# Root means in groups of five columns and a gate bias written into PSUM, in an eight-core decoder layer

## The chip, the cores and the metric

The kernel runs on the 8 cores of one Trainium2 chip. Each core serves one prompt of 2,048 tokens and 16 running sequences of 4 tokens, with the same weights; the cores exchange nothing. The metric is the device time of one execution in microseconds, that of the slowest core. A core has TensorE (PE: matmuls into the 8 banks of PSUM), VectorE (DVE), ScalarE (ACT), GpSimd (POOL) and SyncE (SP, here only a queue of transfers).

## The reference

One layer of a hybrid decoder. Cut to what the change touches:

```python
h = rms_norm(x, norm_pre)                       # mean of squares over 1024, eps 1e-6
proj = h @ w_in                                 # u | v | g_sg | x_lru | g_lru, 1024 each
z = rms_norm(v.reshape(B, T, 4, 256), sg_norm)  # mean over each head group of 256
...                                             # spatial mix of z, RG-LRU branch, merge
x = x + rms_norm(merged @ w_out, norm_post)
x = x + jax.nn.sigmoid(x @ w_ple_gate + b_ple_gate) * (p_l @ w_ple)
```

Everything between `z` and `merged` is left as it is.

## The kernel before

The 2,112 tokens of a core lie in 17 tiles of 128 rows (the last has 64). The program has no scheduler: each engine's list of instructions is written out by hand, and semaphores join them. Three stages follow each other.

**The v stage.** For each tile, x is loaded, squared and summed (ScalarE, `square_x`, L697), turned into a reciprocal root (GpSimd, `rstd`, a product L1245 and a power of -0.5 L1247), normalised (VectorE, `norm_x`, L941) and transposed: tiles 0 to 8 by TensorE (`transposes`, L427) with a copy to SBUF by ScalarE for even tiles (L703) and by VectorE for odd ones (L947), tiles 9 to 16 by a transfer. Then v = h @ w_v is computed in 34 units (`V_UNITS`), each one PSUM bank of 512 columns, which is two head groups: `v_quarter` (L454) makes half a unit in eight matmuls of 256 columns, `v_half` (L438) a whole one in eight of 512. Two squares with sums (ScalarE, `square_v`, L712), one pair on GpSimd for the unit's two columns, and two scalings (VectorE, `norm_v`, L963) empty the bank. Six banks go round, so that unit n + 6 waits until unit n is normalised. The sums and roots lie in the small tile `smalls`, each kind in columns of its own (`sx`, `sv`); a pair on GpSimd handles one column for an x tile and two for a unit, so a tile from 8 on costs three pairs while x tiles remain. While nothing else is there to do, TensorE runs `warm` matmuls of an identity (L419).

**The middle stages** (projections, recurrence, merge) are not touched.

**The last stage.** Per tile: `out_proj` (L642, 16 matmuls of 512 columns), square with sum (L892), root, `out_scale` (L1174) and `out_sum` (L1180) on VectorE, a cast (L898), a transposing transfer, then `gate` (L661, two halves of eight matmuls), `ple` (L677, four matmuls), and on VectorE the gate's bias added from PSUM into SBUF (`gate_bias_add`, L1188, two halves), tanh on ScalarE in place (L904), product with `ple` (L1195) and the sum that is the output (L1201). TensorE's list is `ple`, `gate` of tile t, `out_proj` of tile t + 4, four tiles ahead; the gate has one pair of banks for most tiles. ScalarE takes `square_o(t + 4)` ahead of `tanh_g(t)`, VectorE `out_scale(t + 3)` and the bias ahead of `out_sum(t + 3)` and the products.

## Time and profile before

| | |
|---|---|
| median of 3 runs | 714.07 us (713.66 to 714.1) |
| the profiled execution | 713.62 us |
| its span, slowest core | 712.6 us (cores 710.5 to 712.6) |
| PE busy | 690.7 us, 97% |
| DVE busy | 463.2 us, 65% |
| ACT busy | 338.2 us, 47% |
| POOL busy | 117.4 us, 16% |

Times count from the span's start. Busy TensorE is time with a matmul in flight, so its 97% says little of single stages; the lists of waits name the instruction that sat idle and what released it. A matmul's row includes its drain: eight in a row end later than eight times their spacing. "issue" is idle time for which the profile shows no reason.

### The profile page before, as it was taken

To read this page: it belongs to the slowest core of one execution; us is meant where nothing else is said; L and a number is where in the kernel's file an instruction comes from. 1 tells how busy PE (TensorE), PEld (TensorE's weight loads), DVE (VectorE), ACT (ScalarE), POOL (GpSimd) and SP (SyncE) were. 2 spreads that over 40 slices of the span, in tenths; PEclk is the share of its full clock that TensorE was granted. 3 is DMA by queue.
4 is the path that set the end of the run, shared out by engine and by line. 5 is a ranking of instruction groups with operands and counts; after the bars stand their busy time and mean duration, and the time that the engine had idled before them with its cause. 6 is when DMAs were issued, how large, how long until landed. Compare 5 with 4: busy or idle time off the path is not lost.

```text
span 712.6 us, 10476 instructions; the slowest of 8 cores (710.5 to 712.6 us)
## 1 busy us (share of the span) xinstructions
PE 690.7 (97%) x3864; PEld 336.4 (47%) x3864; DVE 463.2 (65%) x565; ACT 338.2 (47%) x533; POOL 117.4 (16%) x230
## 2 busy tenths in 40 slices
PE   5998899999999999999999999999999999999995
PEld 3673344444444444444444444444444444444442
DVE  2575785789898898989993321412413266877878
ACT  4676435867768586776863112021021134334342
POOL 4588841010100101010111010010110111001000
PEclk9999999999999999999999999999999999999999
DMA  8994364130303123030357230330312697667543
GB/s 191 258 247 83 66 92 72 29 60 1 60 1 60 17 43 59 3 60 1 60 78 200 37 60 1 60 56 4 60 14 46 104 192 177 165 173 180 139 127 112
DMA packets 46500, 61.40 MB, mean 86 GB/s; under 512 B 28017, under 2 KB 28337, under 8 KB 46066
## 3 DMA queue, kind: packets, MB, share of 16 engines
q0 software_dynamic: 12240, 25.20, 22.6%
q1 hardware_dynamic: 34210, 35.53, 18.9%
q8 instruction: 32, 0.52, 0.3%
q14 instruction: 18, 0.15, 0.1%
HBM read 69.91 MB, written 9.72 MB: 112 GB/s over the span
## 4 chain that ended last, share of the span: by engine, by line
PE 83%; DVE 6%; POOL 4%; issue 3%; DMA 2%; ACT 2%; POOLq 0%; DVEq 0%; ACTq 0%
PE psA L472 58%; PE psA L642 8%; PE psA L661 6%; PE psA L438 2%; POOL smalls L1247 2%; PE psA L480 2%; PE psA L506 2%; POOL smalls L1245 2%; DMA ring<-wst 2%; PE psA L677 2%; PE psA L454 2%; DVE mg L1027 1%; DVE ylru L1201 1%; PE psA L494 1%; DVE ylru L1195 1%
## 5 line engine op out<-in xcount | busy, mean ns | idle before, releaser
L472 PE MATMUL psA<-hT,ring 128*128 128x512 bf16 x1536 | 339.4, 379 | 0.5 <-DVE mg L1056 0.5
L472 PEld LDWEIGHTS psA<-hT,ring 128*128 128x128 bf16 x1536 | 148.6, 98 | 177.5 <-issue 1.2
L1237 POOL DMA_DIRECT2D ring<-wst x80 | 43.0, 551 | 422.4 <-PE psA L518 214.0
L854 ACT ACTIVATE S<-psA,hb 128x1024 f32<-128x1024 f32 x16 | 17.8, 1115 | 119.7 <-PE psA L472 116.4
L1027 DVE SCALAR_TENSOR_TENSOR mg<-mg,pv 128x1024 f32<-128x1024 f32 x48 | 61.6, 1283 | 6.2 <-ACT mg L772 5.1
L661 PE MATMUL psA<-hT,zy 128*128 128x512 bf16 (+1 forms) x272 | 61.5, 379 | 0.0
L642 PE MATMUL psA<-ring,mg 128*128 128x512 bf16 (+1 forms) x272 | 61.2, 379 | 0.3 <-DVE zy L1174 0.3
L892 ACT ACTIVATE ylru<-psA 128x1024 bf16<-128x1024 f32 (+1 forms) x17 | 17.4, 1024 | 84.3 <-PE psA L642 84.3
L472 PE MATMUL psA<-zy,ring 128*128 128x512 bf16 x256 | 56.7, 379 | 0.1
L472 PE MATMUL psA<-ylru,ring 128*128 128x512 bf16 x256 | 56.6, 379 | 0.0
L1150 DVE SCALAR_TENSOR_TENSOR tsg<-tsg,psA 128x128 f32<-128x128 f32 x8 | 2.3, 288 | 82.4 <-PE psA L480 82.3
L1245 POOL TENSOR_SCALAR smalls<-smalls 128x1 f32<-128x1 f32 (+3 forms) x68 | 26.5, 390 | 131.3 <-ACT ylru L892 113.3
L438 PE MATMUL psA<-ring,hT 128*128 128x512 bf16 (+1 forms) x176 | 39.7, 379 | 4.9 <-DVE zy L963 4.6
L1247 POOL TENSOR_TENSOR smalls<-smalls,nhalf 128x1 f32<-128x1 f32 (+3 forms) x68 | 42.5, 625 | 10.4 <-POOL smalls L1245 0.5
L1126 DVE SCALAR_TENSOR_TENSOR S<-S,psA 128x1024 f32<-128x1024 f32 x16 | 19.4, 1220 | 35.8 <-PE psA L472 35.8
L642 PEld LDWEIGHTS psA<-ring,mg 128*128 128x128 bf16 (+1 forms) x272 | 26.6, 98 | 32.7 <-issue 1.5
L661 PEld LDWEIGHTS psA<-hT,zy 128*128 128x128 bf16 (+1 forms) x272 | 26.7, 99 | 32.1 <-issue 0.4
L472 PEld LDWEIGHTS psA<-ylru,ring 128*128 128x128 bf16 x256 | 25.0, 98 | 30.0
L1195 DVE SCALAR_TENSOR_TENSOR ylru<-ylru,psA 128x512 f32<-128x512 f32 (+1 forms) x34 | 21.9, 683 | 25.1 <-ACT ylru L904 25.0
L963 DVE TENSOR_SCALAR zy<-psA,smalls 128x256 bf16<-128x256 f32 (+1 forms) x68 | 29.7, 478 | 13.0 <-POOL smalls L1247 13.0
L472 PEld LDWEIGHTS psA<-zy,ring 128*128 128x128 bf16 x256 | 24.4, 98 | 28.6 <-issue 0.5
L1065 DVE TENSOR_TENSOR_SCAN S<-S 128x1024 f32<-128x1024 f32 x16 | 37.2, 2322 | 0.6
(124 smaller groups left out, 843.6 us busy)
## 6 DMA issues: line engine op xcount, KB each, us to landing
ring<-wst POOLq DMA_DIRECT2D x80, 256.0 KB, 6.6
yout<-ylru SPq DMA_DIRECT2D x16, 512.0 KB, 4.9
hT<-xin SPq DMA_DIRECT2D x15, 512.0 KB, 4.9
ylru<-xin SPq DMA_DIRECT2D x8, 512.0 KB, 15.9
mg<-xin SPq DMA_DIRECT2D x8, 512.0 KB, 15.9
hT<-wpg POOLq DMA_DIRECT2D x2, 1024.0 KB, 19.5
S<-pin POOLq DMA_DIRECT2D x1, 1056.0 KB, 10.5
wab<-wabx POOLq DMA_DIRECT2D x1, 512.0 KB, 5.4
```

Source lines behind the costliest of these rows:

```text
L438: i = mm(psA[0:n, b, :].rearrange("p (s t) -> p s t", s=4), lhsT=hT[:, k, t * 128:t * 128 + n], rhs=ring[:, 2 * q:2 * q + 4, k, :], start= ...
L472: m = mm(psA[:, BANKS[key][h], :], lhsT=ring[:, i % NRING, k, :], rhs=src[:, k, c0:c0 + 512], start=(k == 0), stop=(k == KC - 1))
L642: i = mm(psA[0:n, BANKS[("O", t % 2)][hf], :].rearrange("p (s t) -> p s t", s=4), lhsT=mg[:, k, t * 128:t * 128 + n], rhs=ring[:, o0 + 4 * ...
L661: i = mm(psA[0:n, g_banks(t)[hf], :].rearrange("p (s t) -> p s t", s=4), lhsT=x1T(t)[:, k, 0:n], rhs=wg[:, 4 * hf:4 * hf + 4, k, :], start ...
L963: i = tsc(out=zy[0:n, 2 * q:2 * q + 2, t * 128:(t + 1) * 128], in0=src, scalar1=rs, scalar2=None, op0=ALU.mult)
L1027: i = stt(out=xc(u), in0=xlb(u)[:, j:j + 1024], scalar=CW(j, c), in1=xc(u), op0=ALU.mult, op1=ALU.add)
L1065: ve.tensor_tensor_scan(out=wb(u), data0=ab(u), data1=bt(u), initial=init, op0=ALU.mult, op1=ALU.add)._wait_ge(dve_bt, u + 1).then_inc(dve ...
L1126: stt(out=ta(v), in0=ta(v), scalar=1.0, in1=pair(("bA", v)), op0=ALU.add, op1=ALU.mult)._wait_ge(pe_bA, v + 1).then_inc(dve_t1, 1)
L1195: stt(out=tgt(t)[0:n, cs], in0=tgt(t)[0:n, cs], scalar=1.0, in1=psA[0:n, p_banks(t)[hf], :], op0=ALU.add, op1=ALU.mult)._wait_ge(pe_P, 2 * ...
L1237: ge.dma_start(out=ring[:, i % NRING].rearrange("p k n -> p (k n)"), in_=wst[i]).then_inc(d_r[i % NRING], 16)
L1245: ge.tensor_scalar(out=mean, in0=smalls[0:n, c0:c0 + w], scalar1=1.0 / width, scalar2=eps, op0=ALU.mult, op1=ALU.add).then_inc(pool_ms, 1)
L1247: ge.tensor_tensor(out=smalls[0:n, c0 + 2 * w:c0 + 3 * w], in0=mean, in1=nhalf[0:n, 0:w], op=ALU.pow).then_inc(done, 1)
```

## The change

1. **Groups of roots.** `S_GROUPS` lists 25 groups: from tile 8 on, the two units of a tile and the x tile five ahead are one group of five columns (15 of `smalls`, which hold sums, means and roots; eight groups in turn). GpSimd has one pair of instructions for a group, with `nhalf` five columns wide. So that one factor serves both kinds, x is squared with scale 0.5 and its mean is taken over 256. The semaphores of x and v become one (`act_ss`, `pool_rs`), and a group waits for the squares of all its members. The lists of ScalarE and VectorE are put into that order. The last four units are groups of their own.
2. **The start.** TensorE transposes tile 1 ahead of unit 0, then runs 16 `warm` matmuls (in bank 3 instead of 7), and makes unit 0 in one go; unit 1 is split around the transposes of tile 3.
3. **The gate's bias.** `gate_bias_add` goes. ScalarE writes the bias into the gate's banks (`seed_g`) as soon as the tile before has been read from them, the gate's matmuls accumulate onto it (`start=False`), and tanh reads PSUM. `tanh_g(t)` now stands ahead of `square_o(t + 4)`.

```diff
+S_GROUPS = [((), 0), ((), 1), ((), 2), ((), 3), ((), 4), ((0,), 5), ((1,), 6), ((2, 3), 7), ((4, 5), 8), ((6, 7), 9), ((8, 9), 10),
+            ((10, 11), 11), ((12, 13), 12), ((14, 15), None)]
+S_GROUPS += [((2 * t, 2 * t + 1), t + 5 if t + 5 < NT else None) for t in range(8, NT - 2)]
+S_GROUPS += [((no,), None) for no in range(NV - 4, NV)]
...
-            v_quarter(0, 0)
             transposes(1)
-            v_quarter(0, 1)
+            warm(16)
+            v_pair(0)
             transposes(2)
+            v_quarter(1, 0)
             transposes(3)
-            v_pair(1)
+            v_quarter(1, 1)
             v_pair(2)
...
                 for hf in range(2):
                     if t == 0:
                         te.wait_ge(d_wg[hf], 16)
-                    elif t < 14:
-                        te.wait_ge(dve_gb, 2 * t - 1 + hf)
...
+                    te.wait_ge(act_seed, 2 * t + 1 + hf)
                     for k in range(KC):
                         i = mm(psA[0:n, g_banks(t)[hf], :].rearrange("p (s t) -> p s t", s=4), lhsT=x1T(t)[:, k, 0:n], rhs=wg[:, 4 * hf:4 * hf + 4, k, :],
-                               start=(k == 0), stop=(k == KC - 1))
+                               start=False, stop=(k == KC - 1), skip_group_check=True)
...
+            def seed_g(t, hf):
+
+                if t == 0:
+                    for old in BEFORE[("G", 0)]:
+                        se.wait_ge({"bA": dve_t1, "bB": dve_t2}[old[0]], old[1] + 1)
+                    se.wait_ge(d_bg, 16)
+                elif t == 14:
+                    se.wait_ge(dve_x1s, 16)
+                elif t < 14:
+                    se.wait_ge(act_tgt, 2 * t - 1 + hf)
+                else:
+                    se.wait_ge(act_tgt, 2 * t - 3 + hf)
+                act(out=psA[:, g_banks(t)[hf], :], in_=bg[:, hf * 512:(hf + 1) * 512], func=AF.Copy).then_inc(act_seed, 1)
+
             def tanh_g(t):
                 n = rows(t)
+                if t >= 2:
+                    se.wait_ge(dve_y, 2 * t - 2)
                 for hf in range(2):
-                    g = tgt(t)[0:n, hf * 512:(hf + 1) * 512]
-                    act(out=g, in_=g, func=AF.Tanh, scale=0.5)._wait_ge(dve_gb, 2 * t + hf + 1).then_inc(act_tgt, 1)
-
+                    act(out=tgt(t)[0:n, hf * 512:(hf + 1) * 512], in_=psA[0:n, g_banks(t)[hf], :], func=AF.Tanh,
+                        scale=0.5)._wait_ge(pe_G, 2 * t + hf + 1).then_inc(act_tgt, 1)
+                    if t + 1 < NT:
+                        seed_g(t + 1, hf)
...
             for t in range(NT):
+                tanh_g(t)
                 if t + 4 < NT:
                     square_o(t + 4)
-                tanh_g(t)
                 if t + 3 < NT:
                     cast_x1(t + 3)
...
             for t in range(8, NT):
                 if t + 5 < NT:
                     norm_x(t + 5)
-                norm_v(2 * t - 1)
                 norm_v(2 * t)
+                norm_v(2 * t + 1)
...
-                tt(out=tgt(t)[0:n, cs], in0=psA[0:n, g_banks(t)[hf], :], in1=bg[0:n, cs], op=ALU.add)._wait_ge(pe_G, 2 * t + hf + 1).then_inc(dve_gb, 1)
...
-            def rstd(done, before, no, c0, w, n, width, eps):
+            def rstd(done, before, no, c0, n, width, eps, w=1, stride=1):
...
+            def rstd_group(g):
+                vs, x = S_GROUPS[g]
+                c0 = v_column(vs[0]) if vs else 4
+                n = rows(V_UNITS[vs[0]][0][0] if vs else x)
+                rstd(pool_rs, act_ss, squares_upto(g), scol(g) + c0, n, 256, EPS, w=2 * len(vs) + (x is not None), stride=5)
```

Where instructions move, first GpSimd in the v stage, tile 8 (units 16 and 17, x of tile 13). Before (L1245 is the product, L1247 the root, `128x1` an x tile, `128x2` a unit, `ring<-wst` a load of weights):

```order
L1245 TENSOR_SCALAR smalls<-smalls 128x1 [waits act_ssx]
L1247 TENSOR_TENSOR smalls<-smalls,nhalf 128x1 [waits pool_ms]
L1245 TENSOR_SCALAR smalls<-smalls 128x2 [waits act_ssv]
L1247 TENSOR_TENSOR smalls<-smalls,nhalf 128x2 [waits pool_ms]
L1245 TENSOR_SCALAR smalls<-smalls 128x2 [waits act_ssv]
L1247 TENSOR_TENSOR smalls<-smalls,nhalf 128x2 [waits pool_ms]
L1237 DMA ring<-wst 128x1024
```

and with the change, tiles 8 and 9 (L1268 the product, L1270 the root):

```order
L1268 TENSOR_SCALAR smalls<-smalls 128x5 [waits act_ss]
L1270 TENSOR_TENSOR smalls<-smalls,nhalf 128x5 [waits pool_ms]
L1260 DMA ring<-wst 128x1024
L1268 TENSOR_SCALAR smalls<-smalls 128x5 [waits act_ss]
L1270 TENSOR_TENSOR smalls<-smalls,nhalf 128x5 [waits pool_ms]
L1260 DMA ring<-wst 128x1024
```

Six instructions of a tile have become two, which wait for all of its squares.

Then TensorE at the start, from the first transposes on. Before (L427 transposes, L419 warming, L454 half a unit; `hT` is the transposed h, `ring` the weights):

```order
L427 MATMUL psA<-ident,ylru 128x128 x8
L419 MATMUL psA<-ident 128x128 x8
L454 MATMUL psA<-ring,hT 128x256 x8
L427 MATMUL psA<-ident,ylru 128x128 x8
L454 MATMUL psA<-ring,hT 128x256 x8
L427 MATMUL psA<-ident,ylru 128x128 x16
L454 MATMUL psA<-ring,hT 128x256 x32
```

and with the change (L442, L434 and L469 in the same parts):

```order
L442 MATMUL psA<-ident,ylru 128x128 x8
L434 MATMUL psA<-ident 128x128 x8
L442 MATMUL psA<-ident,ylru 128x128 x8
L434 MATMUL psA<-ident 128x128 x16
L469 MATMUL psA<-ring,hT 128x256 x16
L442 MATMUL psA<-ident,ylru 128x128 x8
L469 MATMUL psA<-ring,hT 128x256 x8
L442 MATMUL psA<-ident,ylru 128x128 x8
L469 MATMUL psA<-ring,hT 128x256 x24
```

The second transposes and 16 warming matmuls now stand ahead of the first use of weights, and unit 1 is cut in two by the fourth transposes.

Last, ScalarE in the last stage, one turn of its loop. Before (L892 square, L904 tanh, L898 cast):

```order
L892 ACTIVATE ylru,smalls<-psA 128x1024 [waits pe_o,act_sso]
L904 ACTIVATE ylru<-ylru 128x512 [waits dve_gb] x2
L898 ACTIVATE zy<-zy 128x1024 [waits d_x1T0,dve_x1]
L892 ACTIVATE ylru,smalls<-psA 128x1024 [waits pe_o,act_sso]
L904 ACTIVATE ylru<-ylru 128x512 [waits dve_gb] x2
```

and with the change (L930 tanh, L923 the bias into PSUM, L903 square, L909 cast):

```order
L930 ACTIVATE ylru<-psA 128x512 [waits dve_y,pe_G]
L923 ACTIVATE psA<-usb 128x512 [waits act_tgt]
L930 ACTIVATE ylru<-psA 128x512 [waits pe_G]
L923 ACTIVATE psA<-usb 128x512 [waits act_tgt]
L903 ACTIVATE ylru,smalls<-psA 128x1024 [waits pe_o,act_sso]
L909 ACTIVATE zy<-zy 128x1024 [waits d_x1T0,dve_x1]
```

The tanh waits for TensorE instead of VectorE, stands ahead of the square of the tile four on, and each half is followed by the bias for the next tile.

## Rows read from the trace of the kernel before

**Rows 1.** The list of cores: span and granted clock of the slowest.

```profile
core 1: 712.6 us, clock 0.998
```

**Rows 2.** TensorE's waits, whole span: in total, times, longest.

```profile
PE psA L438 <- DVE zy L963: 4.6, 5, 1.3
...
PE psA L677 <- DVE ylru L1195: 0.8, 1, 0.8
```

**Rows 3.** Busy times: stretch, PE, PEld, DVE, ACT, POOL, clock, DMA share, GB/s.

```profile
60.00:90.00 30.00, 25.40 (x115) 10.75 (x114) 19.92 (x40) 14.00 (x62) 25.27 (x46) 1.00 0.43 75
...
628.83:636.60 7.77, 7.77 (x38) 3.53 (x37) 6.01 (x9) 3.10 (x5) 0.74 (x2) 1.00 0.64 170
```

**Rows 4.** Groups of GpSimd instructions up to 95 us: count, busy, mean ns, idle before.

```profile
L1247 POOL TENSOR_TENSOR smalls<-smalls,nhalf 128x2 f32<-128x2 f32 x32 | 22.4, 699 | 4.7
...
L1247 POOL TENSOR_TENSOR smalls<-smalls,nhalf 128x1 f32<-128x1 f32 x16 | 8.9, 555 | 2.7 <-POOL smalls L1245 0.5
...
L1245 POOL TENSOR_SCALAR smalls<-smalls 128x1 f32<-128x1 f32 x16 | 3.0, 190 | 15.1 <-ACT S L697 14.2
```

**Rows 5.** Timeline of the v stage, about one tile: start, duration, instruction, idle before.

```profile
53.28 7.07 PE L438 MATMUL psA<-ring,hT 128*128 128x512 bf16 x32
...
61.17 1.05 ACT L697 ACTIVATE S<-mg 128x1024 bf16<-128x1024 f32 x1
61.45 1.28 DVE L941 SCALAR_TENSOR_TENSOR ylru<-mg,smalls,ylru 128x1024 bf16<-128x1024 f32 x1 [1.12 <-POOL smalls L1247]
61.50 1.28 POOL L1245 TENSOR_SCALAR smalls<-smalls 128x2 f32<-128x2 f32 x1
...
62.56 0.38 ACT L712 ACTIVATE S<-psA 128x256 bf16<-128x256 f32 x1 [0.24 <-PE psA L438]
62.65 0.87 DVE L963 TENSOR_SCALAR zy<-psA,smalls 128x256 bf16<-128x256 f32 x2
...
63.20 0.20 ACT L712 ACTIVATION_READ_ACCUMULATOR S<-psA 128x1 f32 x1
...
63.66 3.61 PE L438 MATMUL psA<-ring,hT 128*128 128x512 bf16 x16 [1.20 <-DVE zy L963]
...
66.31 1.28 DVE L941 SCALAR_TENSOR_TENSOR ylru<-mg,smalls,ylru 128x1024 bf16<-128x1024 f32 x1 [1.70 <-POOL smalls L1247]
```

**Rows 6.** Timeline of the start, slowest core.

```profile
11.27 1.28 DVE L941 SCALAR_TENSOR_TENSOR ylru<-ylru,smalls,psA 128x1024 bf16<-128x1024 f32 x1 [0.81 <-POOL smalls L1247]
...
15.70 1.87 PE L454 MATMUL psA<-ring,hT 128*128 128x256 bf16 x8 [3.23 <-DMA ring<-wst]
...
17.36 1.06 PE L427 MATMUL psA<-ident,ylru 128*128 128x128 bf16 x8
...
19.29 1.87 PE L454 MATMUL psA<-ring,hT 128*128 128x256 bf16 x8 [0.88 <-DVE hT L947]
...
22.05 1.02 ACT L703 ACTIVATE hT<-psA 128x1024 bf16<-128x1024 bf16 x1 [4.58 <-PE psA L427]
22.90 0.69 DVE L947 COPY hT<-psA 128x1024 bf16<-128x1024 bf16 x1 [2.56 <-PE psA L427]
...
23.22 4.07 PE L454 MATMUL psA<-ring,hT 128*128 128x256 bf16 x32 [0.35 <-ACT hT L703]
...
27.57 1.91 PE L454 MATMUL psA<-ring,hT 128*128 128x256 bf16 x16
```

**Rows 7.** Timeline of TensorE at the start, core 0.

```profile
18.44 1.03 PE L454 MATMUL psA<-ring,hT 128*128 128x256 bf16 x8 [0.88 <-DVE hT L947]
```

**Rows 8.** Timeline of the end.

```profile
702.53 3.62 PE L661 MATMUL psA<-hT,zy 128*64 128x512 bf16 x16
...
705.49 1.37 DVE L1188 TENSOR_TENSOR ylru<-psA,usb 64x512 f32<-64x512 f32 x2
706.20 1.33 ACT L904 ACTIVATE ylru<-ylru 64x512 f32<-64x512 f32 x2 [2.62 <-DVE ylru L1188]
...
708.24 1.28 DVE L1201 SCALAR_TENSOR_TENSOR ylru<-ylru,zy 64x512 f32<-64x512 f32 x2
```

More of the change, by code:

```diff
@@ L46, with squares_upto, v_column @@
 NV = len(V_UNITS)
+S_GROUPS = [((), 0), ((), 1), ((), 2), ((), 3), ((), 4), ((0,), 5), ((1,), 6), ((2, 3), 7), ((4, 5), 8), ((6, 7), 9), ((8, 9), 10),
+            ((10, 11), 11), ((12, 13), 12), ((14, 15), None)]
+S_GROUPS += [((2 * t, 2 * t + 1), t + 5 if t + 5 < NT else None) for t in range(8, NT - 2)]
+S_GROUPS += [((no,), None) for no in range(NV - 4, NV)]
+X_GROUP = {x: g for g, (vs, x) in enumerate(S_GROUPS) if x is not None}
+V_GROUP = {no: g for g, (vs, x) in enumerate(S_GROUPS) for no in vs}
+def squares_upto(g):
+    return sum(2 * len(vs) + (x is not None) for vs, x in S_GROUPS[:g + 1])
+def v_column(no):
+    return 2 if no < 2 else 2 * (no % 2)
 def v_last(qs, tiles):
@@ L207, in build_nc @@
         act_cct = sem("act_cct")
[L209 to L210 removed]
+        act_ss = sem("act_ss")
+        pool_rs = sem("pool_rs")
         dve_xn = sem("dve_xn")
@@ L418, in warm @@
                 for _ in range(n):
-                    mm(psA[:, 7, 0:128], lhsT=ident[:], rhs=ident[:], start=True, stop=True)
+                    mm(psA[:, 3, 0:128], lhsT=ident[:], rhs=ident[:], start=True, stop=True)
             def transposes(t):
@@ L696, in square_x @@
                 n = rows(t)
-                act(out=junk_x(t)[0:n, :], in_=xt(t)[0:n, :], func=AF.Square,
-                    accum_out=smalls[0:n, sx(t):sx(t) + 1])._wait_ge(d_x[t % NXT], 16 * (t // NXT + 1)).then_inc(act_ssx, 1)
+                at = scol(X_GROUP[t]) + 4
+                act(out=junk_x(t)[0:n, :], in_=xt(t)[0:n, :], func=AF.Square, scale=0.5,
+                    accum_out=smalls[0:n, at:at + 1])._wait_ge(d_x[t % NXT], 16 * (t // NXT + 1)).then_inc(act_ss, 1)
             def copy_hT(t):
@@ L940, in norm_x @@
                     ve.wait_ge(d_hT[t % 4], 16 * ((t - 4 - TDMA) // 4 + 1))
[L941 to L942 removed]
+                stt(out=xn(t)[0:n, :], in0=xt(t)[0:n, :], scalar=smalls[0:n, scol(X_GROUP[t]) + 14:scol(X_GROUP[t]) + 15], in1=weight[0:n, :], op0=ALU.mult,
+                    op1=ALU.mult)._wait_ge(pool_rs, X_GROUP[t] + 1).then_inc(dve_xn, 1)
             def copy_hT(t):
@@ L983, in vector_engine @@
             norm_x(4)
+            norm_x(5)
             norm_v(0)
-            norm_x(5)
+            copy_hT(5)
+            norm_x(6)
             norm_v(1)
-            copy_hT(5)
+            norm_x(7)
             norm_v(2)
-            norm_x(6)
             norm_v(3)
+            norm_x(8)
             norm_v(4)
-            norm_x(7)
             norm_v(5)
+            copy_hT(7)
+            norm_x(9)
             norm_v(6)
-            copy_hT(7)
-            norm_x(8)
             norm_v(7)
+            norm_x(10)
             norm_v(8)
-            norm_x(9)
             norm_v(9)
+            norm_x(11)
             norm_v(10)
-            norm_x(10)
             norm_v(11)
+            norm_x(12)
             norm_v(12)
-            norm_x(11)
             norm_v(13)
-            norm_x(12)
             norm_v(14)
+            norm_v(15)
             for t in range(8, NT):
@@ L1180, in out_sum @@
                 tt(out=x1(t)[0:n, :], in0=x1(t)[0:n, :], in1=xo(t)[0:n, :], op=ALU.add)._wait_ge(dve_x1s, t + 1).then_inc(dve_x1, 1)
-            def gate_bias_add(t):
-                n = rows(t)
-                if t == 0:
-                    ve.wait_ge(d_bg, 16)
-                for hf in range(2):
-                    cs = slice(hf * 512, (hf + 1) * 512)
-                    tt(out=tgt(t)[0:n, cs], in0=psA[0:n, g_banks(t)[hf], :], in1=bg[0:n, cs], op=ALU.add)._wait_ge(pe_G, 2 * t + hf + 1).then_inc(dve_gb, 1)
             def out_gate(t):
@@ L1261, in gpsimd_engine @@
             ge.wait_ge(dve_const, 1)
-            rstd_x(0)
-            rstd_x(1)
+            rstd_group(0)
+            rstd_group(1)
             refill(6)
             refill(7)
-            rstd_x(2)
-            rstd_x(3)
-            rstd_x(4)
-            rstd_v(0)
-            rstd_x(5)
-            rstd_v(1)
-            rstd_v(2)
-            rstd_x(6)
-            rstd_v(3)
-            rstd_v(4)
-            rstd_x(7)
-            rstd_v(5)
-            rstd_v(6)
-            rstd_x(8)
-            rstd_v(7)
-            rstd_v(8)
-            rstd_x(9)
-            rstd_v(9)
-            rstd_v(10)
-            rstd_x(10)
-            rstd_v(11)
-            rstd_v(12)
-            rstd_x(11)
-            rstd_v(13)
-            rstd_v(14)
-            rstd_x(12)
-            rstd_v(15)
-            for t in range(8, NT):
-                if t + 5 < NT:
-                    rstd_x(t + 5)
-                rstd_v(2 * t)
-                rstd_v(2 * t + 1)
+            for g in range(2, 14):
+                rstd_group(g)
+            for t in range(8, NT):
+                if t < NT - 2:
+                    rstd_group(t + 6)
+                else:
+                    rstd_group(2 * t - 9)
+                    rstd_group(2 * t - 8)
                 if t in (8, 9):
@@ L1326, in gpsimd_engine @@
             for t in range(NT):
-                rstd(pool_rso, act_sso, t + 1, so(t), 1, rows(t), D, 4.0 * EPS)
+                rstd(pool_rso, act_sso, t + 1, so(t), rows(t), D, 4.0 * EPS)
         def sync_engine():
```

65 lines of the change are left out of this document (25 added, 40 removed).

## The prediction, made before the result was known

> **What bounds the kernel now.** I read the list of cores first, then TensorE's waits, then the busy times by stage, and only then the timeline of the two stages that the change touches. The slowest core's span is 712.6 us and that execution took 713.62, so 1.0 lies around the span [rows 1]. The median of the three runs, 714.07, is 0.45 above that execution; my sum is made against 713.62. Two groups of TensorE's waits lie in the touched stages: 4.6 us on the normalised v (DVE, L963), five times, and 0.8 us near the end on L1195 [rows 2]. Between 60 and 90 us TensorE is busy 25.40 of 30, while GpSimd is busy 25.27; in a period of the last stage (7.77 us) TensorE is busy for all of it, VectorE for 6.01 and ScalarE for 3.10 [rows 3]. So in the last stage only its end can give time, and in the v stage GpSimd sets the pace.
>
> Why GpSimd: from one norm of x to the next (61.45 to 66.31) a tile takes 4.86 us, where TensorE alone would need two units of 1.73, so 3.46 (four units in 7.07, the last one's drain left out) [rows 5]. Three pairs of GpSimd instructions stand in that tile. A product of sums that is issued just behind a norm of x (61.45, both operands in SBUF) lasts as long as that norm, 1.28, instead of the 0.19 of an unhindered one; a root takes 0.555 for one column and 0.699 for two [rows 4, 5]. TensorE then sits 1.20 before the next unit, since the bank six units back has not been normalised [rows 5].
>
> **Part 1, five columns in one pair.** A tile keeps one pair in place of three. From one column to two the root grows by 0.144, so I take 0.555 + 4 x 0.144 = 1.13 for five, an estimate from [rows 4]. Its bounds: no dearer than one column, 0.56; or 5 x 0.699 = 3.5, each column at the whole price of the two-column instruction. I take 1.13, as the two rows lie on one line. The pair then costs 0.19 + 1.13 and a hand-over, 1.5 of 3.46, and GpSimd no longer paces.
>
> The price is a wait: a unit's root now also waits for its partner's squares and for those of x five tiles on. Behind it on VectorE are the norm of that x and the two norms of v, and behind these TensorE. From the start of a tile's first unit to its bank being free: two units on TensorE 3.46; the second unit's squares 0.84 (62.56 to 63.40); x's square 1.15 (1.05 and the read of its sum); product 0.19; root 1.13; norm of x 1.28; norm of the unit 0.87 [rows 4, 5]. Five hand-overs at the 0.14 that lies between the end of L963 and TensorE's start at 63.66 add 0.7 [rows 5]. That is 9.6. The bank is wanted again after six units, 10.4, so 0.8 is to spare. The next product comes 3.46 after this one, when the 1.28 of the norm of x is over, so the hindered product goes too; were it there, it would add 1.1 and cost a wait of 0.3 a round of three tiles, about 1 us in all. All five waits, **4.6**, should go; bounds 3.0 and 4.6. VectorE has 1.28 + 2 x 0.87 = 3.0 and ScalarE 2 x 0.84 + 1.15 = 2.8 a tile, both under 3.46. Behind the stage nothing takes the gain back: the next one starts with TensorE's own matmuls, and the last four units keep roots of their own.
>
> **Part 2, the order at the start.** TensorE waits 3.23 for the first weights until 15.70, does half of unit 0, then the transposes of tile 1, then waits 0.88 for their copy, and does the other half from 19.29 [rows 6]. The norm of x of tile 1 ends at 12.55 (11.27 + 1.28), so these transposes (1.06) and the copy (0.69) fit into the wait, to about 14.4; 16 warming matmuls follow, and both halves of unit 0 run from 15.70 [rows 6]. Against that, unit 1 is cut: its first half waits for ScalarE's copy of tile 2 (1.02), then come the transposes of tile 3, and its second half waits for their copy (0.69) [rows 6].
>
> What this gives hangs on the clock. The profile's column reads full, but eight matmuls of 256 columns take the 1.66 from 15.70 to the start of the next row at 17.36, 0.207 each, and 16 of them at 27.57 end after 1.91, some 0.11 each with the drain off: the two levels, 1.2 and 2.4 GHz [rows 6]. On this core the rise falls into the 32 matmuls from 23.22 (4.07 where 32 at 0.11 would end after some 3.7). On core 0 the matmuls run at the high level from 18.44, after a spell that began there with the first weights [rows 7]. With tile 1's transposes and the warming ones TensorE is busy from 12.6 with gaps of a few tenths, so I let the rise come at about 17.4. Then: first half of unit 0 to 17.4, second to 18.3; transposes of tile 2 done 18.9, copied 20.0; first half of unit 1 20.1 to 21.0; transposes 21.6, copied 22.35; second half to 23.35; unit 2 (16 x 0.11) to 25.1. Before, units 1 and 2 ended at about 27.1 (23.22 + 4.07, less the drain). Gain 2.0, of which I take **1.9**, since later x tiles arrive little ahead of use. With the clock as late as before the same walk gives 27.4, a loss of 0.3 that the shorter waits behind it take back: 0. Bounds of this term: -0.3 and 2.3.
>
> The Trainium skill ("TensorE: Matmul & The Clock Gate", Part 1) says that activity releases the throttled clock and that the moment varies from run to run. By that rule no single time can be promised here and the sum would lie anywhere between 705.8 and 707.7; the trace agrees in that the two cores rose some 5 us apart.
>
> **Part 3, bias written by ScalarE.** VectorE loses 34 additions of about 0.68 (L1188); ScalarE gains 34 copies into PSUM. No row has ScalarE writing PSUM; nearest is the tanh, 1.33 for two of the same size, so 0.66 each (bounds 0.3, and 1.3 for the cost of a 1,024-column one) [rows 8]. Per period ScalarE goes from 3.10 to 4.4 of 7.77 [rows 3]: covered. A seed is ready 1.5 after its half of the gate ends (tanh 0.66, seed 0.66, hand-overs), and the next gate's half begins at least 8 + 4 matmuls of 0.216 (16 in 3.62, the drain left out), 2.6, later even in the last tiles, where no output projection lies between. Without that cover (a seed of 1.8 or more) each of the last three tiles would wait.
>
> At the end the path changes. The 0.8 wait of the PE on L1195 goes, as VectorE has no additions in front of its products [rows 2]. The last gate ends at 706.15 (702.53 + 3.62); VectorE was at the addition until 706.86, then tanh, product, sum, to 709.52 [rows 8]. Now: gate 705.35, tanh of the second half from 705.5 to 706.15, product 0.65, two sums 1.28, hand-overs: 708.2. Together **1.3**; bounds 0.4 and 1.5.
>
> **Sum:** 4.6 + 1.9 + 1.3 = 7.8; 713.62 - 7.8 = **705.8**.
>
> **The rivals.** (a) The clock stays low at the start, as on this core now: term 2 is 0, and 713.62 - 5.9 gives 707.7. For: the spells before 23.22 did not lift it. Against: core 0 [rows 7]. (b) The end gives little, since seeds come late in the last tiles: 713.62 - 6.9 = 706.7. Against: 1.1 to spare. (c) It gets **slower** through the wide root. At 3.5 for a root, behind a hindered product (1.28) and hand-overs, a tile's pair takes 5.03, GpSimd paces again, and nine tiles (8 to 16) wait 9 x 1.57 = 14.1 in place of 4.6; less 1.9 and 1.3 that is 719.9. It decides from a pair of 4.34 a tile (9 x 0.88 = 7.8); up to 3.46 it paces nothing. The slope of 0.144 speaks against it. The Trainium skill ("GPSIMD Engine Reference", 3.1) has some 2.6 cycles for an element, by which five columns would cost hardly more than one; the sum would still be 705.8, as TensorE paces, and the rows, with 0.144 for a second column, are far above that. (d) The grouping alone leaves waits (0.8 to spare used up by late x tiles): up to 2 us less gain, 707 to 708.
>
> **How the numbers follow.** Forecast 0.66 (704.8 to 706.5), (a) 0.14, (b) 0.06, (c) 0.05, (d) 0.09. The range 704.4 to 708.9 takes in (a), (b), (d), and (a) with (b). 0.2%, 1.4 us, is about what a measurement of this kernel can tell from no change. All cases but (c) and mixtures with a root near the turning point are faster by more: faster 0.92, same 0.03, slower 0.05.
>
> **What would show it.** Right: no wait of TensorE on a norm of v after 50 us; roots of five columns near 1.1 and products at 0.19; the first projection some 6.5 earlier; matmuls of 256 columns at 0.11 from about 17.4; no addition on VectorE, and a last sum 1.3 earlier against the last stage's start. Wrong: GpSimd again busy for most of 60 to 80; a wait on the seeds; two waits at the start that leave unit 2's end at 27.

## The result and the profile after

| | before | after |
|---|---|---|
| median, same chips | 713.99 us | 704.39 us |
| the profiled execution | 713.62 | 703.61 |
| its span, slowest core | 712.6 (core 1) | 702.6 (core 2) |

The ratio is 0.9869, 95% interval 0.9857 to 0.9882: 9.6 us gained by the medians (8.4 to 10.2 by the interval), where 7.8 were forecast. The time lies on the lower edge of the stated range, 704.4. That it came so near is partly luck: as the runs below show, a term that was too large made up for a part of one that was too small. Some executions ran in a slower state, in which the cores of one or both dies show a lower granted clock, and they are left out of all times, gains and ratios here.

TensorE's waits in the profile after (in total, times, longest), against [rows 2]:

```profile
PE psA L469 <- DMA ring<-wst: 1.6, 1, 1.6
...
PE psA L453 <- DMA hT<-ylru: 1.2, 1, 1.2
PE psA L469 <- ACT hT L713: 1.2, 1, 1.2
PE psA L469 <- DVE hT L978: 0.9, 1, 0.9
...
PE psA L453 <- ACT hT L713: 0.4, 1, 0.4
```

The five waits on a norm of v and the one on the products at the end are gone, and no wait on the bias is there. Two waits are new in kind, the one on `hT<-ylru` (the transposing transfer of tile 9) and the last one (ScalarE's copy of tile 6); they come up again.

The v stage, by busy time (columns as in [rows 3]) and by GpSimd's groups up to 95 us (as [rows 4]):

```profile
60.00:82.00 22.00, 22.00 (x103) 9.94 (x101) 16.26 (x35) 12.89 (x58) 13.54 (x23) 1.00 0.48 78
```

```profile
L1270 POOL TENSOR_TENSOR smalls<-smalls,nhalf 128x5 f32<-128x5 f32 x10 | 11.7, 1170 | 1.8 <-POOL smalls L1268 0.5
...
L1268 POOL TENSOR_SCALAR smalls<-smalls 128x5 f32<-128x5 f32 x10 | 2.1, 208 | 21.1 <-ACT S L707 21.1
```

TensorE is busy for all of 22 us, GpSimd for 13.5 (before: 25.27 of 30), issues of weights included. That is still more than half, which the prediction gave as a sign of being wrong, but TensorE no longer waits for it. A root of five columns takes 1.17, forecast 1.13; the product 0.21. One tile in the timeline:

```profile
61.64 1.28 DVE L972 SCALAR_TENSOR_TENSOR ylru<-mg,smalls,ylru 128x1024 bf16<-128x1024 f32 x1 [2.02 <-POOL smalls L1270]
...
63.54 0.19 POOL L1268 TENSOR_SCALAR smalls<-smalls 128x5 f32<-128x5 f32 x1 [1.35 <-ACT S L707]
...
63.88 1.19 POOL L1270 TENSOR_TENSOR smalls<-smalls,nhalf 128x5 f32<-128x5 f32 x1
...
65.10 1.28 DVE L972 SCALAR_TENSOR_TENSOR ylru<-mg,smalls,ylru 128x1024 bf16<-128x1024 f32 x1 [0.61 <-POOL smalls L1270]
```

From one norm of x (L972) to the next it is 3.46 in place of 4.86 [rows 5]: TensorE's own pace. The product (63.54) now waits for ScalarE's square of x, starts when the norm of x of 61.64 is over, and lasts 0.19.

The start, TensorE on core 2, against [rows 6]:

```profile
11.69 1.01 PE L442 MATMUL psA<-ident,ylru 128*128 128x128 bf16 x8
12.50 1.31 PE L434 MATMUL psA<-ident 128*128 128x128 bf16 x16
15.45 1.91 PE L469 MATMUL psA<-ring,hT 128*128 128x256 bf16 x16 [1.65 <-DMA ring<-wst]
...
19.01 1.03 PE L469 MATMUL psA<-ring,hT 128*128 128x256 bf16 x8 [1.21 <-ACT hT L713]
...
21.36 2.78 PE L469 MATMUL psA<-ring,hT 128*128 128x256 bf16 x24 [0.87 <-DVE hT L978]
```

All of unit 0 (15.45) runs at 0.11 a matmul, the high level of 2.4 GHz, and unit 2 ends near 24.0 (forecast 25.1, before 27.1; by the median of the eight cores 24.1 against 26.4). The two waits of the cut unit 1 are there (1.21 and 0.87). On three of the eight cores unit 0 still began at the low level; core 3:

```profile
14.77 3.54 PE L469 MATMUL psA<-ring,hT 128*128 128x256 bf16 x16 [0.86 <-DMA ring<-wst]
```

The end, against [rows 8]:

```profile
693.26 3.62 PE L670 MATMUL psA<-hT,zy 128*64 128x512 bf16 x16
...
696.91 0.59 ACT L930 ACTIVATE ylru<-psA 64x512 f32<-64x512 f32 x1 [1.14 <-PE psA L670]
697.61 0.68 DVE L1219 SCALAR_TENSOR_TENSOR ylru<-ylru,psA 64x512 f32<-64x512 f32 x1 [1.05 <-ACT ylru L930]
698.21 1.28 DVE L1225 SCALAR_TENSOR_TENSOR ylru<-ylru,zy 64x512 f32<-64x512 f32 x2
```

From the start of the last gate to the end of the last sum it is 6.23 (693.26 to 699.49) in place of 6.99 (702.53 to 709.52).

### The profile page after: what moved, and what is told of

Its sections match the earlier page's. It is cut to its first block, busy times and chain, and to the rows that moved or that the text cites. A ratio compares the mean times of both kernels' runs of the same rounds, so it can differ in the third digit from the quotient of the medians.

```text
span 702.6 us, 10394 instructions; the slowest of 8 cores (701.6 to 702.6 us)
## 1 busy us (share of the span) xinstructions
PE 683.6 (97%) x3819; PEld 336.3 (48%) x3880; DVE 441.9 (63%) x531; ACT 358.6 (51%) x567; POOL 89.8 (13%) x178
## 4 chain that ended last, share of the span: by engine, by line
PE 88%; DMA 6%; DVE 2%; issue 1%; ACT 1%; POOL 0%; SPq 0%; POOLq 0%; DVEq 0%; ACTq 0%
PE psA L487 61%; PE psA L670 8%; PE psA L658 8%; PE psA L453 4%; DMA ylru<-xin 4%; PE psA L495 2%; DMA hT<-ylru 2%; PE psA L686 2%; PE psA L521 2%; PE psA L509 1%; DVE mg L1059 1%; ACT S L707 0%; DVE ylru L972 0%; DVE S L1097 0%; POOL smalls L1270 0%
## 5 line engine op out<-in xcount | busy, mean ns | idle before, releaser
L487 PE MATMUL psA<-hT,ring 128*128 128x512 bf16 x1499 | 336.0, 379 | 2.8 <-issue 0.8
L865 ACT ACTIVATE S<-psA,hb 128x1024 f32<-128x1024 f32 x16 | 17.8, 1115 | 119.7 <-PE psA L487 116.4
L487 PE MATMUL psA<-zy,ring 128*128 128x512 bf16 x248 | 55.2, 379 | 0.6
L1206 DVE SCALAR_TENSOR_TENSOR zy<-psA,smalls,smp 128x1024 f32<-128x1024 f32 (+1 forms) x17 | 21.8, 1282 | 43.4 <-POOL smalls L1270 43.4
L903 ACT ACTIVATE ylru<-psA 128x1024 bf16<-128x1024 f32 (+1 forms) x17 | 17.4, 1024 | 49.9 <-PE psA L658 49.9
L1158 DVE SCALAR_TENSOR_TENSOR S<-S,psA 128x1024 f32<-128x1024 f32 x16 | 19.4, 1220 | 35.8 <-PE psA L487 35.8
L1164 DVE SCALAR_TENSOR_TENSOR S<-S,psA 128x1024 f32<-128x1024 f32 x16 | 19.5, 1221 | 23.8 <-PE psA L487 23.8
L866 ACT ACTIVATE S<-psA,hb 128x1024 f32<-128x1024 f32 x16 | 17.8, 1113 | 32.7 <-PE psA L487 32.7
L723 ACT ACTIVATE S<-psA 128x256 bf16<-128x256 f32 (+1 forms) x68 | 25.3, 380 | 16.0 <-PE psA L453 13.7
```

The costliest lines, as they stand in the source:

```text
L487: m = mm(psA[:, BANKS[key][h], :], lhsT=ring[:, i % NRING, k, :], rhs=src[:, k, c0:c0 + 512], start=(k == 0), stop=(k == KC - 1))
L723: act(out=junk_v(no)[0:n, hh * 256:(hh + 1) * 256], in_=psA[0:n, b, hh * 256:(hh + 1) * 256], func=AF.Square, accum_out=smalls[0:n, at + h ...
L865: act(out=ta(v), in_=pair(("ma", v)), func=AF.Tanh, scale=0.5, bias=HBMA(c))._wait_ge(pe_ma, v + 1).then_inc(act_ma, 1)
L1158: stt(out=ta(v), in0=ta(v), scalar=1.0, in1=pair(("bA", v)), op0=ALU.add, op1=ALU.mult)._wait_ge(pe_bA, v + 1).then_inc(dve_t1, 1)
L1164: stt(out=tb(v), in0=tb(v), scalar=1.0, in1=pair(("bB", v)), op0=ALU.add, op1=ALU.mult)._wait_ge(pe_bB, v + 1).then_inc(dve_t2, 1)
L1206: stt(out=x1(t)[0:n, :], in0=o2, scalar=smalls[0:n, so(t) + 2:so(t) + 3], in1=npost[0:n, :], op0=ALU.mult, op1=ALU.mult)._wait_ge(pool_rso ...
```

## The experiments

Times are medians; ratios are to the kernel before, run on the same chips beside each kernel. "Slower than the whole change" goes by the two ratios. Diffs are cut to the lines that carry the idea. "First projection" is the start of TensorE's first matmul behind the v stage, the median over the eight cores of the profiled execution: 89.5 before, 81.6 after.

**1 to 3. Each part alone.** Starting from the kernel before, only the lines of one part: the groups with their orders (`e1_roots`), the order at the start (`e1_start`), or the bias (`e1_bias`). The second, for instance (TensorE's list; VectorE's copies take their new order too):

```diff
-            v_quarter(0, 0)
             transposes(1)
-            v_quarter(0, 1)
+            warm(16)
+            v_pair(0)
             transposes(2)
+            v_quarter(1, 0)
             transposes(3)
-            v_pair(1)
+            v_quarter(1, 1)
...
```

> Part 1 alone (groups of roots; the start and the last stage as before). Theory (the prediction's first term): TensorE's five waits on the norm of v go and nothing else changes, -4.6 us against the kernel before, ratio 0.9936; five-column roots at 1.17, no wait on L963's successor after 50 us. Rival 1: the grouping also makes waits of its own (a unit's root waits for its partner and for x five tiles on), gain only 3 or less, ratio above 0.9958. Rival 2: the parts are not additive, and part 1 frees more than its five waits because units ahead of tile 8 are no longer late either: gain 6 or more, ratio under 0.9916.

> Part 2 alone (order at the start, 16 warming matmuls; roots and last stage as before). Theory: the clock rises in the warming matmuls ahead of the first weights, unit 2 ends near 24 instead of 27, and the whole shift reaches the first projection: -2.5 to -3, ratio about 0.996. Rival (the prediction's rival a): the clock stays low until after 20 us on most cores, 0, ratio 1.000. Second rival: the shift is taken back before the first projection, since with three pairs a tile GpSimd paces the units from about 30 us on: unit 2 ends near 24, but the first projection comes less than 1 us earlier, ratio above 0.9985.

> Part 3 alone (bias written into PSUM by ScalarE; v stage and start as before). Theory by the trace after: -1.8 (0.8 to 1.1 from the wait on L1195 and 0.7 from the end chain), ratio 0.9975. The prediction's own term: -1.3, ratio 0.9982; its bounds 0.4 to 1.5. Rival: the gain seen at the end belongs to other parts (the cores differ by up to 2 us in their spans anyway): within 0.5 of the kernel before.

| | us | before beside it | ratio, 95% interval | gain | first projection |
|---|---|---|---|---|---|
| roots | 706.82 | 713.61 | 0.9905 (0.9892 to 0.9919) | 6.8 | 82.6 |
| start | 711.20 | 713.61 | 0.9967 (0.9955 to 0.9980) | 2.4 | 87.0 |
| bias | 711.86 | 713.61 | 0.9977 (0.9967 to 0.9986) | 1.75 | 89.3 |

Part 1 gives 2.2 more than its five waits (its rival 2), the others about what the trace after suggested. The sum, 10.95, is 1.35 more than the whole change gives. Worked out from the four intervals, that difference is uncertain by 1.7, so the times alone don't show that the parts overlap. The first projection points to an overlap in the v stage: it moves by 6.9 and 2.5 with parts 1 and 2 alone, and by 7.9 with the whole change.

**4. The whole change with the old start.** The order of before in TensorE's list and in the copies on VectorE; parts 1 and 3 stay.

> The whole change with the order at the start as before (parts 1 and 3 together). Theory: parts 1 and 2 overlap, since both only bring tile 9 forward to the moment at which its transposing transfer lands; so the sum of parts 1 and 3 alone holds, 6.8 + 1.75 = 8.5, ratio 0.988, and the start is worth about 1 in the whole. Rival: the parts are independent and the whole lacks 1.3 for another reason: whole less part 2's 2.4, that is -7.2, ratio 0.990.

704.46 against 713.72, ratio 0.9875 (0.9859 to 0.9892), a gain of 9.3 by the medians and 8.9 by the ratio: parts 1 and 3 add up (8.55 alone). On top of them the start is worth 0.3 to 0.4, which these runs don't tell from nothing. Alone it gave 2.4; by the ratios the difference is 1.9, just outside an uncertainty of 1.7 worked out from the three intervals. The theory's overlap is there, but its place was only half right: of the whole change's eight cores two, 0 and 2, wait for tile 9's transfer (0.43 and 1.24). Six, these two among them, wait earlier, for ScalarE's copy of tile 6. Core 1 of the whole change, first ScalarE, then TensorE:

```profile
29.05 1.06 ACT L707 ACTIVATE S<-mg 128x1024 bf16<-128x1024 f32 x1 [0.69 <-DMA mg<-xin]
...
32.23 1.06 ACT L707 ACTIVATE S<-ylru 128x1024 bf16<-128x1024 f32 x1 [0.58 <-DMA ylru<-xin]
...
34.01 1.02 ACT L713 ACTIVATE hT<-psA 128x1024 bf16<-128x1024 bf16 x1
```

```profile
32.35 1.91 PE L469 MATMUL psA<-ring,hT 128*128 128x256 bf16 x16
35.17 1.89 PE L453 MATMUL psA<-ring,hT 128*128 128x512 bf16 x8 [0.91 <-ACT hT L713]
...
43.01 7.15 PE L469 MATMUL psA<-ring,hT 128*128 128x256 bf16 x64
```

ScalarE sat idle until the loads of x tiles 7 and 8 landed (29.05, 32.23); the copy of tile 6 stands behind them in its list, and TensorE behind the copy. The row at 43.01 (units 12 to 15) starts between 42.5 and 43.6 on the cores of the whole change (median 43.0), and at 43.0 to 44.4 with the old start (median 43.3), although unit 4 had started 1.2 earlier (median 26.8 against 28.0). So 0.9 of the 1.2 is taken back there, at the copy that stands behind the loads of x.

A second cause isn't separated from this one: luck with the clock. In the profiled execution with the old start the second half of unit 0 already runs at the high level on five of the eight cores; in `e1_roots`, whose v stage is the same, on two, and in the kernel before on one. The first projection comes at a median of 81.7 there and at 82.6 in `e1_roots`. So differences under 1 us in that column can be chance, and a part of the small worth of the start here may be too.

**5. No warming matmuls.** The whole change with one line less:

```diff
             transposes(1)
-            warm(16)
             v_pair(0)
```

> The whole change without the 16 warming matmuls between the transposes of tile 1 and unit 0. Theory 1: it is these matmuls that bring the rise of TensorE's clock ahead of unit 0; without them unit 0 runs at 0.21 for a matmul of 256 columns for most of its 16, unit 2 ends 1 to 2 us later and so does the first projection: 0.8 to 1.7 slower than the whole change, ratio to the kernel before 0.988 to 0.990 where the whole change has 0.987. Theory 2: the clock is up by the transposes and the earlier warming ones, or unit 2 waits for tile 3's copy and its weights anyway: within 0.4 of the whole change.

706.10 against 713.61, ratio 0.9899 (0.9884 to 0.9914): 2.1 slower than the whole change, with an uncertainty of 1.4, so theory 1's 0.8 to 1.7 fits. Unit 0 begins at the low level on all eight cores (its row lasts 3.42 to 3.57; with the warming, 1.91 on five of eight). On core 1 of the whole change the eight transposes ahead of the 16 already run at the high level (0.61), so what the 16 do there is not shown. Core 2, without them:

```profile
15.30 3.57 PE L469 MATMUL psA<-ring,hT 128*128 128x256 bf16 x16 [1.83 <-DMA ring<-wst]
18.66 1.06 PE L442 MATMUL psA<-ident,ylru 128*128 128x128 bf16 x8
```

With unit 1 cut and no warming the kernel is 1.7 slower than with the old start (704.46), but the two intervals overlap, so that the cut alone costs is not shown.

**6. Three pairs again.** The whole change, its orders and its waits for whole groups kept, but each member of a group with a pair of its own:

```diff
-                rstd(pool_rs, act_ss, squares_upto(g), scol(g) + c0, n, 256, EPS, w=2 * len(vs) + (x is not None), stride=5)
+                cols = [(v_column(no), 2) for no in vs] + ([(4, 1)] if x is not None else [])
+                for c0, w in cols:
+                    rstd(pool_rs, act_ss, squares_upto(g), scol(g) + c0, n, 256, EPS, w=w, stride=5)
...
```

> The whole change with its orders and its waits for whole groups kept, but three pairs of GpSimd instructions for a group again (two columns, two columns, one). Theory: the number of instructions is what counts. Three roots of 0.70, 0.70 and 0.56, three products and three hand-overs take 3.2 in series where one pair takes 1.6; behind the squares that is 1.6 later, 0.9 of it is slack, so some 0.7 for each round of three tiles, about +2; if one product of the three is again issued behind a norm of x (1.28 for 0.19), GpSimd paces at 4.3 or more and it is +5 to +7. Ratio to the kernel before 0.990 to 0.996. Rival: the order of the lists (norm of x ahead of both norms of v, squares of v together) gave the gain, not the fewer instructions: within 0.5 of the whole change, ratio 0.987.

712.06 against 713.59, ratio 0.9981 (0.9972 to 0.9990): 8 slower than the whole change, about as much as part 1 gives. The number of instructions decides, not the order of the lists; the size is above the upper bound I gave. The pair for x stands last of the three here, so the norm of x waits for all three; a run with it first was not made. GpSimd, VectorE and TensorE on core 0:

```profile
65.83 0.19 POOL L1273 TENSOR_SCALAR smalls<-smalls 128x2 f32<-128x2 f32 x1 [0.64 <-ACT S L712]
...
66.17 0.71 POOL L1275 TENSOR_TENSOR smalls<-smalls,nhalf 128x2 f32<-128x2 f32 x1
66.97 0.19 POOL L1273 TENSOR_SCALAR smalls<-smalls 128x2 f32<-128x2 f32 x1
67.31 0.69 POOL L1275 TENSOR_TENSOR smalls<-smalls,nhalf 128x2 f32<-128x2 f32 x1
68.08 0.19 POOL L1273 TENSOR_SCALAR smalls<-smalls 128x1 f32<-128x1 f32 x1
68.42 0.56 POOL L1275 TENSOR_TENSOR smalls<-smalls,nhalf 128x1 f32<-128x1 f32 x1
68.92 0.61 POOL L1265 DMA_DIRECT2D ring<-wst  x1
69.01 1.28 DVE L977 SCALAR_TENSOR_TENSOR ylru<-mg,smalls,ylru 128x1024 bf16<-128x1024 f32 x1 [1.49 <-POOL smalls L1275]
69.60 0.74 POOL L1273 TENSOR_SCALAR smalls<-smalls 128x2 f32<-128x2 f32 x1
...
71.34 1.02 PE L458 MATMUL psA<-ring,hT 128*128 128x512 bf16 x4 [0.73 <-DVE zy L1000]
```

From the first product to the next group's (65.83 to 69.60) GpSimd has no idle time worth naming, and the next norm of x stands 4.34 behind the last one (64.67, 69.01); this takes in the 0.64 for which GpSimd waited for ScalarE ahead of 65.83. I had left out two things: the issue of a load of weights, 0.61, is on GpSimd's list too, and the first product of a group is hindered by the norm of x that the group before has just released (0.74 in place of 0.19).

**7, 8. A wider root.** One more root on dummy data for each of the seven groups of tiles 8 to 14: of 20 columns behind the pair (`e3_wide20`), or of 8 ahead of it (`e3_ahead8`).

```diff
+                if 14 <= g < 21:
+                    ge.tensor_tensor(out=wide_out[:], in0=wide_in[:], in1=nhalf[:, 0:20], op=ALU.pow)
...
```

> The whole change with one more root of 20 columns on dummy data behind each of the seven groups of tiles 8 to 14, at 0.40 + 20 x 0.154 = 3.5. A tile then takes GpSimd 5.1 in place of 1.6. Theory (the prediction's rival c: GpSimd paces the units from 3.46 a tile on): six or seven times 1.6 less 0.9 of slack, +9 to +11, and +16 or more if the product falls behind a norm of x again. Rival: VectorE and ScalarE have their roots early enough that a longer GpSimd only uses up idle time: under +2.

> The whole change with a root of 8 columns on dummy data ahead of the pair of each of the seven groups of tiles 8 to 14 (0.40 + 8 x 0.154 = 1.6, so 3.2 a tile on GpSimd, still under 3.46). Theory (the prediction's 0.8 of slack in the time from a tile's first unit to its bank being free): 1.6 and a hand-over exceed it by 0.8, once for each round of three tiles, so two or three waits of TensorE on the norm of v of some 0.8 each, +1.6 to +2.4. Rival 1: the slack is larger than that, nothing. Rival 2: what cost three pairs 7.8 was not the delay but GpSimd's time as a whole, and 3.2 a tile already paces: +5 or more.

`e3_wide20`: 722.14 against 713.59, ratio 1.0116 (1.0100 to 1.0131), 18 slower than the whole change. The 20 columns take 3.53, and GpSimd is busy 17.3 of the 18 us from 60. Rival (c) of the prediction is the right mechanism. More than +9 to +11 came because the lateness goes on: TensorE waits for norms of v as late as 99.3 us, in the first projections, and then 3.35 for VectorE's first product there, which stands behind the last norms of v in its list. The 16 matmuls behind this wait take 6.50 in place of 3.61, at a granted clock of 0.53, so nearly all at the low level:

```profile
112.50 6.50 PE L489 MATMUL psA<-hT,ring 128*128 128x512 bf16 x16 [3.35 <-DVE mg L1091]
```

`e3_ahead8`: 708.28 against 713.72, ratio 0.9929 (0.9914 to 0.9944), 4 slower. Three waits on the slowest core, 2.4 together, the first of them here:

```profile
56.83 1.64 POOL L1285 TENSOR_TENSOR wide_out<-wide_in,nhalf 128x8 f32<-128x8 f32 x1 [2.80 <-ACT S L709]
58.53 0.19 POOL L1271 TENSOR_SCALAR smalls<-smalls 128x5 f32<-128x5 f32 x1
...
59.99 0.63 POOL L1263 DMA_DIRECT2D ring<-wst  x1
...
60.07 1.28 DVE L975 SCALAR_TENSOR_TENSOR ylru<-mg,smalls,ylru 128x1024 bf16<-128x1024 f32 x1 [4.12 <-POOL smalls L1273]
...
60.64 2.23 POOL L1285 TENSOR_TENSOR wide_out<-wide_in,nhalf 128x8 f32<-128x8 f32 x1
...
62.40 3.61 PE L455 MATMUL psA<-ring,hT 128*128 128x512 bf16 x16 [0.78 <-DVE zy L998]
...
68.88 1.63 POOL L1285 TENSOR_TENSOR wide_out<-wide_in,nhalf 128x8 f32<-128x8 f32 x1
68.93 1.28 DVE L975 SCALAR_TENSOR_TENSOR ylru<-mg,smalls,ylru 128x1024 bf16<-128x1024 f32 x1 [1.57 <-POOL smalls L1273]
```

The first wait is what the slack of the prediction gives: the pair starts 1.7 later (58.53 less 56.83) and TensorE waits 0.78, which costs 0.95 (experiment 9 shows why), so some 0.75 was to spare (forecast 0.8). The other two follow a tile apart, not three tiles: with an issue of weights and a dummy root of 2.23 beside a norm of x, GpSimd needs 4.4 a tile. The root that was issued inside a norm of x (60.64, the norm from 60.07 to 61.35) ends where one of 1.64 would that began near the norm's end; the root issued just ahead of a norm (68.88) is not hindered. The first projection comes 2.8 later than in the whole change (84.4, 81.6); the rest of the 4 lies behind it, where TensorE waits 1.4 on `mg` for VectorE's first product (0.3 in the whole change).

**9. The square first.** ScalarE's square of tile t + 4 back ahead of the tanh of tile t.

```diff
-                tanh_g(t)
                 if t + 4 < NT:
                     square_o(t + 4)
+                tanh_g(t)
```

> The whole change with ScalarE's square of the output projection of tile t + 4 back ahead of the tanh of tile t, as before the change. Theory: the bias of tile t + 1 is then written only after out_proj(t + 4), its square (1.2), a tanh (0.6) and the write (0.6), and TensorE waits some 2.5 in each of 13 tiles: +30 to +34, ratio near 1.03. Rival: the write needs only the tanh to have read the bank, and the slack in ScalarE (4.4 of 7.77 busy) takes the other order as well: under +2.

745.48 against 713.59, ratio 1.0449 (1.0434 to 1.0464): 41 slower than the whole change. The mechanism is the theory's: 13 waits, 33.7 together, on the bias written by ScalarE.

```profile
PE psA L670 <- ACT psA L923: 33.7, 13, 2.6
```

```profile
579.08 3.62 PE L670 MATMUL psA<-hT,zy 128*128 128x512 bf16 x16
582.53 3.62 PE L658 MATMUL psA<-ring,mg 128*128 128x512 bf16 x16
588.74 5.03 PE L670 MATMUL psA<-hT,zy 128*128 128x512 bf16 x16 [2.59 <-ACT psA L923]
...
612.88 3.61 PE L670 MATMUL psA<-hT,zy 128*128 128x512 bf16 x16 [2.59 <-ACT psA L923]
```

What I had missed is TensorE's clock: after three of these waits a gate takes 5.03 to 5.30 in place of 3.61, 4.8 in all, and the granted clock is 0.91 in the stretches of 20 us around them. The other 2 are in the way the list counts. A row that waits for nothing starts 3.45 behind the start of the row before it (579.08, 582.53), 0.17 ahead of that row's end, for a row of 3.62 includes the drain; a listed wait begins only at the end (582.53 + 3.62 + 2.59 = 588.74). So each wait costs 0.17 more than the list says, and 13 of them 2.2. With 33.7 and 4.8 that is 40.7. On core 0, which has the same waits and three slow gates, the time from the first gate to the last is 155.02 in place of 114.30, 40.7 more. The reordering of ScalarE's list, one line of the diff, is what makes part 3 a gain.

**10 to 12. Can tile 9's wait go?** Tile 9's norm out of its group and ahead of it (`e2_tile9`); three loads of SyncE's queue moved behind the transposing transfer of tile 11 (`e4_loads`); tile 9 transposed by TensorE (`e4_tdma10`).

```diff
+            square_x(9)
             square_v(6)
             copy_hT(6)
             square_v(7)
-            square_x(9)
...
```

```diff
-            sp.dma_start(out=nsg[0:64, :], in_=norms[:, D:2 * D].broadcast_to([64, D])).then_inc(d_nsg, 16)
...
+                if t == TDMA + 2:
+                    sp.dma_start(out=nsg[0:64, :], in_=norms[:, D:2 * D].broadcast_to([64, D])).then_inc(d_nsg, 16)
...
```

```diff
-TDMA = 9
+TDMA = 10
...
```

> The whole change with tile 9's norm taken out of its group: a root of its own (one column) right behind the group of units 4 and 5, so that its transposing transfer starts some 1.5 to 2.5 earlier. Theory: the wait of up to 1.24 for this transfer at tile 9 is what keeps the three parts from adding up (6.8 + 2.4 + 1.75 = 10.9 alone, 9.6 together); without it the slowest cores gain 0.5 to 1, ratio 0.986 to 0.9865. Rival: the transfer lands no earlier, or cores that have no such wait are as slow: within 0.3 of the whole change.

> The whole change with three loads of the queue of SyncE (norm weights, state, bias of the spatial mix; 0.5 MB in all), which stand ahead of tile 9's transposing transfer, moved behind that of tile 11. Theory: this transfer takes 13 to 15 from issue to landing, and tile 10's 9, because of what is in the queue ahead of it; with the loads behind it lands 1 or more earlier, the waits of 0.4 and 1.2 that two cores had for it go, and the slowest cores gain 0.4 to 1: ratio 0.9855 to 0.9865. Rival: the queue is not what makes it late (the weights on the other queue share the engines), or cores without that wait set the time: within 0.3 of the whole change.

> The whole change with tile 9 transposed by TensorE and copied by VectorE instead of by a transfer. Theory: TensorE pays 0.45 on every core for eight transposes and the wait for tile 9's transfer goes; tile 10's lands by 55, ahead of its use near 57. -0.8 on a core with the longest wait, +0.45 on a core without: within 0.5 of the whole change, ratio 0.9865 to 0.9875. Rival: tile 10's transfer is then first in the queue and late in the same way, or VectorE's copy delays the norms of v: +0.5 to +1.5.

`e2_tile9`: 708.00 against 713.59, ratio 0.9924 (0.9912 to 0.9937), 4 **slower** than the whole change; both theories missed. ScalarE's list is the reason:

```profile
32.62 1.06 ACT L707 ACTIVATE S<-ylru 128x1024 bf16<-128x1024 f32 x1 [1.38 <-DMA ylru<-xin]
35.40 1.06 ACT L707 ACTIVATE S<-ylru 128x1024 bf16<-128x1024 f32 x1 [1.62 <-DMA ylru<-xin]
...
37.17 1.02 ACT L713 ACTIVATE hT<-psA 128x1024 bf16<-128x1024 bf16 x1
```

```profile
38.33 3.57 PE L453 MATMUL psA<-ring,hT 128*128 128x512 bf16 x8 [4.23 <-ACT hT L713]
```

The square of tile 9 now waits for its load (35.40), the copy of tile 6 behind it, and TensorE 4.23 behind that, after which its clock is at the low level again (eight matmuls of 512 columns in 3.57). It is the copy behind a load of experiment 4, made worse.

`e4_loads`: 703.85 against 713.72, ratio 0.9861 (0.9844 to 0.9877). Tile 9's transfer on core 2, after and here (one tile's view, from issue to landing):

```profile
DMA to landing us min/median/max: 14.5/14.5/14.5
```

```profile
DMA to landing us min/median/max: 8.5/8.5/8.5
```

No core waits for it any more, so what stood ahead of it in the queue made it late. The Trainium skill ("DMA: Bandwidth & Descriptors", Two DMAs through the same engine are not ordered) says that within one queue of one engine descriptors start in order; the 14.5 and 8.5 agree. The time is the lowest of all kernels here, 0.6 under the whole change by the ratios, but the intervals overlap: not shown to be faster. So the wait for tile 9, which the theory of `e2_tile9` held to be what keeps the parts from adding up, is not shown to cost anything. `e4_tdma10`: 704.85 against 713.72, ratio 0.9878 (0.9859 to 0.9897), the same as the whole change within its interval, as its theory said.

## Why the prediction came out as it did

| term | forecast (bounds) | alone | on top of the other parts |
|---|---|---|---|
| part 1 | 4.6 (3.0 to 4.6) | 6.8 | |
| part 2 | 1.9 (-0.3 to 2.3) | 2.4 | 0.3 to 0.4, not told from 0 |
| part 3 | 1.3 (0.4 to 1.5) | 1.75 | |

**Part 1: the mechanism held, the size was too small.** GpSimd paced the stage, and one pair in place of three took it off: the period is 3.46, the five waits are gone, the root's slope was right (1.13 forecast, 1.17 measured), and in the groups of five columns the hindered product went. The step that failed is the upper bound, "bounds 3.0 and 4.6": I took the five listed waits, at their listed length, for all that grouping could free. In the run with part 1 alone it is 6.8 (5.8 to 7.7 by the interval). First, a listed wait leaves out the drain, 0.17 each (experiment 9). [Rows 5] had it: a tile took 4.86, which is 1.40 above 3.46, with a listed wait of 1.20. The five waits cost 5.4 in place of 4.6. From tile 8's first unit to the first projection core 1 needs 31.8 in place of 36.7, 4.9 less, since a new wait for tile 9's transfer (0.35, with its drain 0.5) is paid out of the 5.4. Second, work ahead of the stage that I priced was late for the same reason: units 4 to 11 take 15.24 in place of 16.04, in gaps too short for the list of waits, and the wait of 0.3 to 0.7 for the norm of x of tile 5, which stood behind a norm of v, is gone. From the transposes of tile 4 to the first projection core 1 saves 6.1 in all.

**Part 2: two steps failed, in opposite directions.** "I let the rise come at about 17.4": on five of eight cores unit 0 ran at the high level from its first matmul, and experiment 5 shows that it takes the 16 warming matmuls for that. The Trainium skill ("TensorE: Matmul & The Clock Gate", Part 1), which the prediction drew on, says that the moment of release varies from run to run; the eight cores agree, with 1.91 to 3.54 for the same 16 matmuls. The other step is "of which I take 1.9, since later x tiles arrive little ahead of use": I named the next limit and priced it at 0.1. It takes back most of the gain when part 1 has already brought these units forward: of 1.2 at unit 4, 0.3 is left at unit 12.

**Part 3: right in kind, 1.75 where 1.3 was forecast, a difference inside the interval (1.0 to 2.4).** Seeds and the tanh from PSUM take 0.59 to 0.60 (forecast 0.66), no gate waits for a seed. In the chain at the end 0.76 came where 0.5 was forecast: from the end of the last gate's matmuls to the last sum it is 2.61 (696.88 to 699.49) where my walk had 2.85. The other 1.0 lies ahead of the last gate: the listed wait of 0.8 that was there and its drain of 0.17.

**The rivals.** (a), a clock that stays low at the start, did not decide: it was low on three cores of eight, and the start mattered little. (b) and (d) did not come: no wait on seeds, none on a norm of v. (c) is real, and its step "up to 3.46 it paces nothing" failed: with 3.2 a tile experiment 6 loses 8 and experiment 8 loses 4, since the issue of a load of weights (0.6) and an instruction hindered by a norm of x count on GpSimd as well. Whether the whole gain is used up at 4.34 was not tested; by these runs that point lies between the 3.2 of experiment 6 (712.06) and the 5.1 of `e3_wide20` (722.14). Its nine tiles were too many too: the change has seven groups from tile 8 on with two units each, and only four of them have five columns. The whole change is not near that point: 1.6 for the pair, 2.2 with an issue.

Open: whether part 2 is worth anything in the whole, how much of its small worth there is the luck of the clock, and from which pace of GpSimd on the gain is gone.
